# Index query tiles over 392 token columns in place of 520

**Trace summary.** One profiled execution on the slowest core, in us unless ns is written; L12 is line 12 of the kernel. 1 busy time (PEld: TensorE's weight loads), 2 busy tenths in 40 slices (PEclk: granted clock), 3 DMA queues, 4 the chain that ended last, 5 costly groups with the idle time before them and its releaser, 6 DMA issues.

```text
span 2020.5 us, 36371 instructions
## 1 busy us (share of the span) xinstructions
PE 1959.8 (97%) x15186; PEld 1812.4 (90%) x15186; DVE 1209.9 (60%) x1596; ACT 534.8 (26%) x730; POOL 911.4 (45%) x760
## 2 busy tenths in 40 slices
PE   5799999998999999999999999999999999999997
PEld 2479999898999999999999999999999998887775
DVE  4166676676999999995566677667554611142223
ACT  4122222343333333332111212222222311132223
POOL 0133445554545555544444344444565443344441
PEclk9799999999999999999999999999999999999999
DMA  9963332544233232334332333334566564634233
GB/s 352 349 196 84 83 83 79 157 117 134 68 93 93 75 91 71 89 93 124 87 86 76 79 93 93 93 86 107 163 199 207 168 209 147 189 107 147 104 104 126
DMA packets 325031, 257.95 MB, mean 128 GB/s; under 512 B 8603, under 2 KB 275031, under 8 KB 323623
## 3 DMA queue, kind: packets, MB, share of 16 engines
q1 hardware_dynamic: 311759, 227.03, 38.3%
q0 software_dynamic: 5120, 16.77, 2.5%
q10 hardware_dynamic: 8064, 12.87, 1.9%
HBM read 245.63 MB, written 11.48 MB: 127 GB/s over the span
## 4 chain that ended last, share of the span: by engine, by line
PE 72%; issue 13%; POOL 8%; DMA 3%; SPq 2%; DVE 2%; ACT 1%; POOLq 0%; DVEq 0%; ACTq 0%
PE acc L1473 61%; POOL wlo L479 8%; DMA ring<-in_w_ada 2%; PE ps L1711 1%; PE ps L1587 1%; PE ps L1727 1%; PE ps L1473 1%; PE ps L1699 1%; PE acc L1487 1%; PE ps L1633 1%; PE ps L1774 1%; SPq L333 1%; PE ps L1919 1%; SPq L350 1%; PE ps L1796 0%
## 5 line engine op out<-in xcount | busy, mean ns | idle before, releaser
L479 POOL TENSOR_TENSOR wlo<-raw,whi 128x512 fp32r<-128x512 f32 (+1 forms) x612 | 789.9, 1322 | 895.8 <-ACT whi L605 895.8
L1473 PE MATMUL acc<-act_hi,whi 128*128 128x260 f32 x3744 | 765.7, 286 | 5.8 <-POOL wlo L479 3.4
L1473 PE MATMUL acc<-act_hi,wlo 128*128 128x260 f32 x3744 | 754.5, 283 | 0.0
L1473 PE MATMUL acc<-act_lo,whi 128*128 128x260 f32 x3744 | 752.9, 283 | 0.0
L1473 PEld LDWEIGHTS acc<-act_hi,whi 128*128 128x128 f32 x3744 | 579.4, 189 | 30.6 <-issue 20.3
L1473 PEld LDWEIGHTS acc<-act_hi,wlo 128*128 128x128 f32 x3744 | 576.9, 188 | 0.0
L1473 PEld LDWEIGHTS acc<-act_lo,whi 128*128 128x128 f32 x3744 | 576.9, 188 | 0.0
L605 ACT CAST whi<-raw 128x2048 fp32r<-128x2048 f32 (+1 forms) x153 | 279.2, 1825 | 970.1 <-PE acc L1473 792.3
L1342 DVE TENSOR_TENSOR big<-acc,big 128x520 f32<-128x520 f32 x16 | 11.2, 698 | 155.5 <-PE acc L1473 155.5
L1919 PE MATMUL ps<-whi,act_hi 128*128 128x512 f32 x256 | 103.1, 403 | 0.0
L1919 PE MATMUL ps<-whi,act_lo 128*128 128x512 f32 x256 | 101.1, 395 | 0.0
(11 more groups left out here) (311 smaller groups left out, 2377.8 us busy)
## 6 DMA issues: line engine op xcount, KB each, us to landing
raw<-in_w_in SPq DMA_DIRECT2D x105, 1024.0 KB, 5.8
ring<-in_w_ada SPq DMA_DIRECT2D x32, 1024.0 KB, 9.6
raw<-in_w_a_proj SPq DMA_DIRECT2D x16, 1024.0 KB, 6.1
gate_unit<-in_w_ada SPq DMA_DIRECT2D x16, 1024.0 KB, 5.8
raw<-in_w_out SPq DMA_DIRECT2D x16, 1024.0 KB, 5.1
raw<-in_w_b_proj SPq DMA_DIRECT2D x16, 512.0 KB, 4.7
x_tok<-in_x_prompt SPq DMA_DIRECT2D x4, 1024.0 KB, 16.5
att_dram<-silu_ga ACTq DMA_DIRECT2D x16, 256.0 KB, 4.4
```

The source lines that it names most:

```text
L479: return nc.gpsimd.tensor_tensor(wlo[p][:, a:b], raw[p][:, a:b], whi[p][:, a:b].bitcast(F32), ALU.subtract)
L1473: last = mm(dst[:, a, 0:HALF], w, x[:, k, a * HALF:(a + 1) * HALF], start=(k == 0 and n == 0), stop=(k == kt - 1 and n == 2))
```

**Timings so far.**

- time, median of 3 runs: 2021.41 us (2020.41 to 2024.11)
- span of the profiled execution (the same kind of time, of one execution): 2020.5 us
- TensorE products, busy: 1959.8 us (97%), 15186 products
- VectorE, busy: 1209.9 us (60%)
- GpSimd, busy: 911.4 us (45%)
- ScalarE, busy: 534.8 us (26%)
- chain that ended last, products of the tiles (line 1473): 61%
- granted TensorE clock, 155 to 340 us: 1.00

**Computes.**

```python
topk = min(TOPK_MAX, s // 4)                   # prompt: min(256, 128) = 128
...
def _indexer_topk(qi, wi, ki, q_pos, topk):
    s = jnp.einsum('bqhd,bsd->bqhs', qi, ki, preferred_element_type=jnp.float32)
    score = jnp.einsum('bqh,bqhs->bqs', wi.astype(jnp.float32), jax.nn.relu(s))
    k_pos = jnp.arange(ki.shape[1], dtype=jnp.int32)
    causal = k_pos[None, :] <= q_pos[:, None]
    score = jnp.where(causal[None], score, -jnp.inf)
    _, idx = lax.top_k(score, topk)
    valid = idx <= q_pos[None, :, None]
    return idx, valid
```

**Change tried.** Index query tiles multiply the columns 128 to 519 (`QT` = 392: prompt tokens 128 to 511 and the samples) in one product per weight block and term, into one bank, and VectorE rotates and splits the same columns.

```diff
+QT = TOK - P
...
             h = 2 * i + p
             if not first:
                 dve.wait_ge(S("idx_mm"), h - 1)
-            rope(Q_A + 1 + i, p, N_A + 1 + i, qiT[p][:], S("qi_ready"), h + 1,
-                 src=ps[:, 0:2, 0:HALF] if first and not p else None, split=(qis[p][:, 0, :], qis[p][:, 1, :]))
+            src = ps[:, 0, 0:QT] if first and not p else acc[p][:, 0, 0:QT]
+            dst, part = qiT[p][:, P:TOK], swp[:, P:TOK]
+            dve.wait_ge(unit_done[p], Q_A + 1 + i + 1)
+            v.tensor_tensor(dst, src, cosT[:, P:TOK], ALU.mult)
+            v.tensor_tensor(part[0:64], src[64:128], sinT[64:128, P:TOK], ALU.mult)
+            v.tensor_tensor(part[64:128], src[0:64], sinT[0:64, P:TOK], ALU.mult).then_inc(acc_free[p], 1)
+            dve.wait_ge(acc_free[p], N_A + 1 + i + 1)
+            step(v.tensor_tensor(dst, dst, part, ALU.add))
+            step(v.tensor_copy(qis[p][:, 0, :], qiT[p][:, P:SEQ]))
+            v.tensor_tensor(qis[p][:, 1, :], qiT[p][:, P:SEQ], qis[p][:, 0, :].bitcast(F32), ALU.subtract
+                            ).then_inc(S("qi_ready"), 1)
+            dve.wait_ge(S("qi_ready"), h + 1)
             v.tensor_copy(qiS_rows[:, :, :, bass.ds(h, 1)],
                           qiT[p][:, SEQ:TOK].rearrange("p (r j) -> p r j", j=4).unsqueeze(3))
...
+            spans = [(dst[:, 0, 0:QT], slice(P, TOK))] if query else [
+                (dst[:, a, 0:HALF], slice(a * HALF, (a + 1) * HALF)) for a in range(2)]
...
                 for n, (w, x) in enumerate(((wh, hi_), (wh, lo_), (wl, hi_))):
-                    for a in range(2):
-                        last = mm(dst[:, a, 0:HALF], w, x[:, k, a * HALF:(a + 1) * HALF],
-                                  start=(k == 0 and n == 0), stop=(k == kt - 1 and n == 2))
+                    for o, s in spans:
+                        last = mm(o, w, x[:, k, s], start=(k == 0 and n == 0), stop=(k == kt - 1 and n == 2))
...
-            tile(Q_A + 1, 0, N_A + 1, parts=S("act_lo_ready"), free=False, ks=range(4 * g, 4 * g + 4), dst=ps)
+            tile(Q_A + 1, 0, N_A + 1, parts=S("act_lo_ready"), free=False, ks=range(4 * g, 4 * g + 4), dst=ps,
+                 query=True)
...
-        tile(Q_A + 1, 1, N_A + 1, hi_first=True)
+        tile(Q_A + 1, 1, N_A + 1, hi_first=True, query=True)
...
         with pe.Fori(2, 8) as i:
-            tile(Q_A + 1 + i, 0, N_A + 1 + i)
+            tile(Q_A + 1 + i, 0, N_A + 1 + i, query=True)
             score(2 * i - 1, 1)
-            tile(Q_A + 1 + i, 1, N_A + 1 + i)
+            tile(Q_A + 1 + i, 1, N_A + 1 + i, query=True)
             score(2 * i, 0)
```

More of the change, by code:

```diff
@@ L1440, in tile @@
         def tile(q, p, fills, kt=KT, hi_=act_hi, lo_=act_lo, parts=None, free=True, between=None,
-                 early=None, spent=False, ks=range(KT), dst=None, hi_first=False):
+                 early=None, spent=False, ks=range(KT), dst=None, hi_first=False, query=False):
             if free:
@@ L1450, in tile @@
                     for x in (hi_, lo_):
-                        for a in range(2):
-                            mm(dst[:, a, 0:HALF], whi[p][:, k * P:(k + 1) * P], x[:, k, a * HALF:(a + 1) * HALF],
-                               start=(k == 0 and x is hi_), stop=False)
+                        for o, s in spans:
+                            mm(o, whi[p][:, k * P:(k + 1) * P], x[:, k, s], start=(k == 0 and x is hi_), stop=False)
                 pe.wait_ge(lo_ready[p], q + p)
                 for k in range(KT):
-                    for a in range(2):
-                        last = mm(dst[:, a, 0:HALF], wlo[p][:, k * P:(k + 1) * P], hi_[:, k, a * HALF:(a + 1) * HALF],
-                                  start=False, stop=(k == KT - 1))
+                    for o, s in spans:
+                        last = mm(o, wlo[p][:, k * P:(k + 1) * P], hi_[:, k, s], start=False, stop=(k == KT - 1))
                 last.then_inc(unit_done[p], 1)
@@ L1605, in first_score @@
                 score(0, 0)
-        tile(Q_A + 2, 0, N_A + 2, between=first_score)
+        tile(Q_A + 2, 0, N_A + 2, between=first_score, query=True)
         score(1, 1)
-        tile(Q_A + 2, 1, N_A + 2)
+        tile(Q_A + 2, 1, N_A + 2, query=True)
         score(2, 0)
         with pe.Fori(2, 8) as i:
-            tile(Q_A + 1 + i, 0, N_A + 1 + i)
+            tile(Q_A + 1 + i, 0, N_A + 1 + i, query=True)
             score(2 * i - 1, 1)
-            tile(Q_A + 1 + i, 1, N_A + 1 + i)
+            tile(Q_A + 1 + i, 1, N_A + 1 + i, query=True)
             score(2 * i, 0)
```

**Estimate beforehand.** TensorE was taken to set the pace between about 145 and 340 us; 14 tiles x 3.5 us = 49 us, plus about 1 us at the start, were to be saved, giving 1971 us, range 1964 to 1981.

**Outcome.** The edit saved 1.8% of the run time.

The changed kernel takes 1986.19 us in the median (1983.62 to 1986.40, 4 runs), the kernel before 2022.76 us (2020.41 to 2025.94, 4 runs). The ratio is 0.9817, with a 95% interval of 0.9805 to 0.9829: 36.6 us less. The gain is clear of the noise, but at 1.8% it counts as the same where a change has to reach 2% to count as faster. The span of the profiled execution went from 2020.5 to 1984.6 us, 35.9 us less.

A forecast was written before the change was run, and what follows sets the result against it.

The forecast's parts named there:

- 14 tiles of 3.5 us: Index query tiles: 48 products of 392 columns replace 96 of 260, 3.5 us less per tile, 49 us over 14 tiles.
- 1 us at the start: Start of the kernel: about 1 us gained, on top of the 49 us from 14 tiles.
- a wide product: Index query tiles: about 0.42 ns a column with nothing on top, so 392 columns take 0.164 to 0.17 us.
- Other engines taking over: Index stage: weight buffer ready after 8.2 us, wanted after about 11; VectorE's 8.7 us per head fits a 9.5 us period narrowly.
- The tiles that do not pay: First two of sixteen tiles: the second's 3.5 us become idle time before VectorE's rotation; the first is spread over w_ada loading.
- The later stages simply move ahead: Stages after the index stage: they wait on the same engines and should simply move ahead.
- The other side: Index tiles: consecutive products into one bank no longer overlap, 0.34 us each, 16 us a tile, about 2085 us; chance of slower 0.02.

The follow-up runs named there:

- tiles in halves: The changed kernel with the 392 columns of an index query tile multiplied in two products of 196 in two banks instead of one; 2011.82 us.

**Why the prediction was right in kind and too large.**

**The cause of the gain.** The index stage was bound by TensorE's rate, and the change makes a tile cheaper: 96 products of 260 columns, 0.12 us each, became 48 products of 392 columns, 0.179 us each, 11.5 us against 8.6 us. Between the first and the last index score product lie 13.5 such tiles, which makes 39 us; measured were 39.9 us (192.3 to 152.4 us). The same columns in 96 products of 196 gained only 11 us there, since a product with its own weight load then still took 0.111 us, and that kernel took 2011.8 us. So both belong to the gain: columns left out, and half as many products.

**The term that was mis-sized.** The prediction added up 14 tiles of 3.5 us and 1 us at the start. The count of 14 was right (13.5 in the index stage and a half ahead of it), the 3.5 us were not. It put a wide product at 0.42 ns a column, 0.164 to 0.17 us, and a tile at 3.5 us less; it measured 0.179 us and 2.9 us less. By the two profiled executions, 35.9 us apart, the forecast gain of 50 us was 14 us too large: 7 to 8 us of this are the price of the tile, 1.9 us were lost ahead of the first score product and 4.8 us behind the last, both treated below. The error lay in the reading of a row: nine weight loads that start within 1.23 us were matched with the eight products behind them, 2,944 columns. But a load starts with the product ahead of its own. The span covers the last product of the tile before (260 columns) and the first seven score products (2,432 columns), together 2,692, which gives 0.457 ns a column, in line with the 0.12 us for 260 columns that stood in the next row. The Trainium skill, in "TensorE: Matmul & The Clock Gate", section "Wait — 56ns, not 53.3ns?", gives N / 2.4 GHz + about 2.5 ns from start to start at the full clock; by that, an estimate, 392 columns would take 0.166 us; this trace shows 0.179 us, and the measurement decides.

**Other engines taking over.** The prediction saw the weight buffer ready 8.2 us after its tile and VectorE fitting narrowly. Both held: VectorE, with about 9.1 us of work per head in place of the 8.7 us forecast, still waits 1.05 us per head for TensorE, and a refilled buffer is ready some 4 us before TensorE comes back.

**The tiles that do not pay.** The prediction left out the first two of the sixteen tiles: they would bring nothing. That was right, but not that they cost nothing. It let the 3.5 us saved in the second tile become idle time ahead of VectorE's rotation. Idle time was not free: the wait grew from 1.15 to 4.10 us, the granted clock fell from 2.4 to 1.2 GHz, and the next products took 0.327 us each instead of 0.179 us. Filling the wait with products that nobody reads brought 1.9 us back there. With the first two tiles put back to 520 columns the same 1.9 us came back, and the kernel took 1978.8 us against 1986.2 us; how much of the remaining difference is due to these tiles is not shown. That about 1 us was forecast for the start and 0.8 us came out there is luck: the 0.8 us hold these 1.9 us lost, 1.5 us won by half a tile, and 1.2 us by which the w_ada stage ended earlier, a difference that is also found between kernels with the same work up to there.

**"The later stages simply move ahead."** The prediction put their change at nothing; in the profiled execution they took 4.8 us more. In the stage of keys and values a gather was issued as long after the last score product as before (8.7 us), but landed 0.7 us later. TensorE's wait for it was 2.1 us long instead of 1.4 us and the clock fell after it: 124.5 us instead of 122.2 us, and 122.6 us with the wait filled. With the tiles in halves and with the first two tiles put back this wait was 1.36 and 1.44 us, without a fall, so it is not shown that the change causes this loss; why the gather landed later stays open. The attention stage took 472.4 us instead of 470.4 us. A wait for GpSimd's low parts was 3.83 us long there instead of 3.40 us (the clock falls after it in both kernels), which makes 0.4 us. In the kernel before, the clock then stays at 2.4 GHz after that stage's last wait of 3.07 us; in the changed kernel it falls there, after a wait of the same length. It falls there in the three other variants too (tiles in halves, first two tiles put back, waits filled); why it does not in the kernel before was not tried and stays open.

**The other side.** The prediction's way to a slower kernel, that consecutive products into one bank would each take their full 0.34 us, did not come about: they start 0.179 us apart in one bank.

**What to carry to other kernels.**

The price of a product is read from start to start of products of the same kind, and where only the weight loads have rows, each is counted with the product ahead of it. Cutting columns pays in full only while a product stays above the least spacing of a load and a product (about 0.11 us here), so columns left out are worth most when they also let two products become one. The part that ends ahead of a wait was better left at work here: shortening it made the wait longer, and the wait took the clock with it.

**What the runs showed of the hardware.**

At the full clock the starts of products with 128x128 weights of their own followed about 4 ns + 0.446 ns a column (0.12 us at 260, 0.179 us at 392, 0.233 us at 512 columns in the last stage), but did not go below about 0.11 us (0.111 us at 196 columns, 0.113 us at 9). The Trainium skill says in "TensorE: Matmul & The Clock Gate", section "Back-to-back issue gap", that in a stream of weight loads and products the spacing is set by both; the trace agrees in that 196 columns take 0.111 us and not the 0.091 us of the line, though no run here separates the load from the product. At the lower clock 392 columns took 0.327 us and 260 columns 0.217 us, one column a cycle of 1.2 GHz, so that the fall costs a factor of 1.8 and not of 2.

Behind the w_ada stage, TensorE's waits of up to 1.69 us left the clock at 2.4 GHz in all five traces. One of 2.11 us, one of 4.10 us and the wait for GpSimd's low parts in the attention stage, 2.54 to 3.83 us long, came with a fall each time, in the kernel before too. The wait of 3.07 us was followed by a fall in four traces and by none in the kernel before, so its length alone does not decide.
